# Mixing the gate and pooling groups in every prompt tile, and one small product moved by a merge block

## The chip, the cores and the metric

The program runs on all 8 cores of one Trainium2 chip. Each core works alone on its own rows; nothing is exchanged between cores. The metric is device time in microseconds (us) of the slowest core. The kernel before takes 829.17 us, the median of 3 runs (829.13 to 829.23).

## What is computed

One layer of a streaming encoder. An input row of 1024 channels is RMS-normalised and multiplied by `w_in`, which gives seven parts: `a`, `g_a`, `u`, `v`, `g_b` (512 wide each), `r_a`, `r_b` (1024 wide each).

```python
    pa = _pool_mix(a, prev_pool, pos0).reshape(B, L, N_POOL_GROUPS, POOL_GROUP)
    pa = jnp.einsum('blgc,gcd->blgd', pa, w_pool).reshape(B, L, D_POOL) * pool_scale
    y_a = (jax.nn.silu(g_a) * pa) @ w_a
    v_hat = _layernorm(v, ln_g, ln_b)
    y_b = (jax.nn.silu(g_b) * _spatial_gate(u, v_hat, w_s, b_s, sgu_chunk)) @ w_b
    merged = jax.nn.sigmoid(r_a) * y_a + jax.nn.sigmoid(r_b) * y_b
    return x + merged @ w_o, a, v_hat
```

`_pool_mix` is a trailing mean over 2, 4, 8 or 16 positions (one window for each of four channel groups of 128) minus the row itself. `_spatial_gate` mixes the positions of a 128-position chunk with one 128x128 matrix for each channel group, adds a bias and multiplies by `u`. A final RMSNorm follows. Four prompt streams of 8192 positions and 32 sample streams of 64 positions are computed.

## The kernel before

**Tiling.** A core owns 4096 prompt positions, as eight prompt tiles of 512 positions, and 256 sample positions, as one sample tile. All weights stay on the chip in bf16. Channels lie on the partitions, so a product gives 128 channels x 512 positions in one PSUM bank. There are eight banks (`NPS = 8`) and ten scratch tiles `tmp` (`NTMP = 10`), and both are taken in a ring.

**Order.** A small scheduler (`Sched`) records operations in program order. Each engine issues its own operations in that order and waits on semaphores for its inputs. So the order in which the Python functions are called is the order on TensorE, ScalarE, VectorE, GpSimd and the DMA queues.

**Stages of a prompt tile**, in TensorE's order:
- V: four groups of 8 products, layer-normalised into `n_buf` (`v_mm`, `v_norm`).
- O of the tile before: four pieces of 16 products with `Wo`. VectorE adds each half to the residual (L570), ScalarE squares and sums (L574), GpSimd makes the root, VectorE scales (L582), a DMA stores.
- Pooling groups, here A0 to A3 (`a_group`): 8 products for `a`, copied out by ScalarE (L440), and 8 for `g_a`, through SiLU on ScalarE (L444). VectorE puts 16 carried columns in front (L441), makes g+1 shifted additions (L453), the mean minus the row into `pa` (L464) and saves the last 16 columns in `carry` (L475). `a_finish` is then one product of `pa` with `w_pool` (tile `Wp`), and VectorE's L482 multiplies it with scale and SiLU into `fa`.
- Gate groups, here B0 to B3 (`gb_group`): 8 products for `g_b` with SiLU (L492) and 8 for `u`, multiplied by VectorE (L497). `z_group` is then four products of 128 columns, and VectorE's L526 and L529 make `s_bf`.
- Merge (`merge_block`, eight blocks j): 8 products `r_a`, 8 `r_b`, each through a sigmoid (L537, L540), then 4 products `Wa` x `fa`, which read all four groups of `fa`, and 4 of `Wb` x `s_bf`; VectorE multiplies and adds (L545, L549, L551).

**Where the order is set.** In the seven later prompt tiles `stage_A` runs A0 to A3 and calls `a_finish` of group g right behind group g+1; `stage_B` runs B0 to B3, calls the last `a_finish` behind B0 and each `z_group` behind the next gate group. The first prompt tile and the sample tile run together in `stage_AB`: an order written out by hand, with queues that call `z_group` one step and `a_finish` two steps after their group, and for the sample tile the mean (L464) one step after the group. What is not finished at the end of `stage_AB` is returned: the last prompt group and the last sample group. For the sample group the mean is issued in that return statement. `stage_M` gives both to merge block 0 as `mid`, where `merge_block` calls `a_finish` for them between the `r_b` products and the `Wa` products. In the sample tile GpSimd makes the shifted additions.

Of the kernel before, what the change touches and what calls it, by code (L numbers as in the profile page):

```python
# [124 lines left out]
def build_program(NT):  # L125
# [35 lines left out]
    with ExitStack() as st:  # L161
# [98 lines left out]
        def next_tmp():  # L260
            k = take("tmp", NTMP)
            return tmp[k], ("tmp", k)
# [104 lines left out]
        def win_group(t, c0):  # L367
            return group(t.T, [(win_w(kc, c0), t.hT[:, kc, :]) for kc in range(8)],
                         [("Win", c0 // 256)] + t.khT)
# [55 lines left out]
        def tv(buf, lo, hi, sample):  # L425
            if sample:
                return buf[:, 0:320].rearrange("p (s l) -> p s l", s=4)[:, :, lo:hi]
            return buf[:, lo:hi]

        def a_group(t, g):  # L430
            sl, ksl = next_tmp()
            L = 80 if t.sample else H + TP
            bank, bk = win_group(t, C_A + g * P)
            if t.sample:
                tg = tails[:, g, :].rearrange("p (s h) -> p s h", s=4)
                S.add("act", lambda e: e.activation(out=tv(sl, H, L, True), in_=bank[:, 0:TS].rearrange(
                    "p (s l) -> p s l", s=4), func=AF.Copy), [bk], [ksl])
                S.add("pool", lambda e: e.tensor_copy(out=tv(sl, 0, H, True), in_=tg), [("tails", g)], [ksl])
            else:
                S.add("act", lambda e: e.activation(out=sl[:, H:L], in_=bank[:, :], func=AF.Copy), [bk], [ksl])  # L440
                S.add("dve", lambda e: e.tensor_copy(out=sl[:, 0:H], in_=carry[:, g, :]), [("carry", g)], [ksl])  # L441
            bank2, bk2 = win_group(t, C_GA + g * P)
            sg, ksg = next_tmp()
            S.add("act", lambda e: e.activation(out=sg[:, 0:t.T], in_=bank2[:, 0:t.T], func=AF.Silu), [bk2], [ksg])  # L444
            src, ksrc = sl, ksl
            bufs = [next_tmp() for _ in range(min(g + 1, 2))]
            w = WINDOWS[g]
            eng = "pool" if t.sample else "dve"
            for i in range(g + 1):
                k = 1 << i  # L450
                lo = H - w + 2 * k
                dst, kdst = bufs[i % len(bufs)]
                S.add(eng, lambda e, dst=dst, src=src, lo=lo, k=k: e.tensor_tensor(  # L453
                    out=tv(dst, lo, L, t.sample), in0=tv(src, lo, L, t.sample), in1=tv(src, lo - k, L - k, t.sample),
                    op=ALU.add), [ksrc], [kdst])
                src, ksrc = dst, kdst
            return lambda: a_mean(t, g, w, L, sl, ksl, src, ksrc, sg, ksg)
# [21 lines left out]
        def a_finish(t, ag):  # L479
            g, pi, sg, ksg = ag  # L480
            bank, bk = group(t.T, [(Wp[:, g, :], pa[pi][:, 0:t.T])], ["Wp", ("pa", pi)])
            S.add("dve", lambda e: e.scalar_tensor_tensor(  # L482
                out=t.fa[:, g, :], in0=bank[:, 0:t.T], scalar=psc_col(g), in1=sg[:, 0:t.T],
                op0=ALU.mult, op1=ALU.mult), [bk, "cols", ksg], [t.kfa[g]])


        def gb_mm(t, g):
            return win_group(t, C_GB + g * P)

        def gb_act(t, bank, bk):  # L490
            sg, ksg = next_tmp()
            S.add("act", lambda e: e.activation(out=sg[:, 0:t.T], in_=bank[:, 0:t.T], func=AF.Silu), [bk], [ksg])  # L492
            return sg, ksg
# [7 lines left out]
        def gb_group(t, g, early):  # L501
            sg = early[(t, g)] if (t, g) in early else gb_act(t, *gb_mm(t, g))
            return gb_u(t, g, *sg)
# [179 lines left out]
        t0, t1 = tiles[0], tiles[1]  # L683
# [85 lines left out]
        early = {}  # L769
# [79 lines left out]
        def carry_in(g):  # L849
            bankh, bkh = group(H, [(win_w(kc, C_A + g * P), hTh[:, kc, :]) for kc in range(8)],  # L850
                               [("Win", g // 2), "hTh"])
            S.add("act", lambda e: e.activation(out=carry[:, g, :], in_=bankh[:, 0:H], func=AF.Copy), [bkh],
                  [("carry", g)])


        def stage_A(ts):
            pend = []
            for g in range(4):
                for t in ts:
                    if t.first:  # L860
                        carry_in(g)
                    if len(pend) == 2:
                        a_finish(*pend.pop(0))
                    ag = a_group(t, g)()
                    if len(ts) == 1 and pend:
                        a_finish(*pend.pop(0))
                    pend.append((t, ag))
            return pend

        def stage_B(ts, pend, early=(), before_z=None):  # L870
            gbs = []
            for g in range(4):
                for t in ts:
                    gg = gb_group(t, g, early)
                    if pend:
                        a_finish(*pend.pop(0))
                    if len(gbs) == len(ts):
                        if before_z is not None and g == 1 and t is ts[0]:
                            before_z()
                        z_group(*gbs.pop(0))  # L880
                    gbs.append((t, gg))
            for x in gbs:
                z_group(*x)

        def stage_AB(tp, ts, early, before_z):


            seq = [("B", tp, 0), ("B", ts, 0), ("B", tp, 1), ("A", tp, 0), ("B", ts, 1), ("A", ts, 0), ("A", tp, 1),
                   ("B", tp, 2), ("A", ts, 1), ("B", ts, 2), ("A", tp, 3), ("B", tp, 3), ("A", ts, 3), ("B", ts, 3),
                   ("A", tp, 2), ("A", ts, 2)]  # L890
            zq, aq, mq = [], [], []
            for i, (kind, t, g) in enumerate(seq):
                if kind == "A":
                    if t.first:
                        carry_in(g)
                    ag = a_group(t, g)
                    if t.sample:
                        mq.append((i + 1, t, ag))
                    else:
                        aq.append((i + 2, t, ag()))  # L900
                else:
                    zq.append((i + 1, t, gb_group(t, g, early)))
                while aq and aq[0][0] <= i:
                    a_finish(*aq.pop(0)[1:])
                while zq and zq[0][0] <= i:
                    if before_z is not None:
                        before_z()
                        before_z = None
                    z_group(*zq.pop(0)[1:])
                while mq and mq[0][0] <= i:  # L910
                    mi, mt, mean = mq.pop(0)
                    aq.append((mi + 1, mt, mean()))
                    aq.sort(key=lambda x: x[0])
            for _, t, gg in zq:
                z_group(t, gg)
            return [x[1:] for x in aq] + [(mt, mean()) for _, mt, mean in mq]

        def stage_M(t, nxt, nx, mid=(), at2=None):
            pks = []

            def scale_next():
                if pks:
                    s, pk = pks.pop(0)
                    transpose_dma(prep_scale(pk), nxt, s)
            for j in range(8):
                merge_block(t, j, mid if j == 0 else ())
                scale_next()
                if j == 2 and at2 is not None:
                    at2()
                if nx is not None and j < nxt.ns:  # L930
                    pks.append((j, prep_square(nx[j])))
            while pks:
                scale_next()
# [1 line left out]
        def load_next(t, after=()):  # L935
            return [load_x_sub(t, s, after) for s in range(t.ns)]

        pend = stage_AB(t0, t1, early, set_up)
        nx = load_next(tiles[2], [("Wb", 3)])
        dma("sp", fg_row[:, :], fg_d.partition_broadcast(P), [], ["fg_row"], "c")  # L940
        stage_M(t0, None, None, pend, late)
# [7 lines left out]
        for ti in range(2, NTT):  # L949
            t = tiles[ti]  # L950
            nxt = tiles[ti + 1] if ti + 1 < NTT else None
            for s in range(t.ns):
                v_norm(t, s, *v_mm(t, s))
            if prev is not None:
                stage_O(prev[0], prev[1], False)
            pend = stage_A([t])
            nx = load_next(nxt) if nxt is not None else None
            stage_B([t], pend)
            if t.last_prompt:
                state_rows(carry, [("carry", g) for g in range(4)], H, [(1, spp_d[:, :])])  # L960
            stage_M(t, nxt, nx)
            prev = (t, load_next(t))
        stage_O(prev[0], prev[1], True)

# [97 lines left out]
```

How the kernel before makes its waits and increments, by code:

```python
    def emit_engine(self, eng_name, eng):  # L98
        seen = {}
        for op in self.ops[eng_name]:
            for d in op.deps:
                sem, val = d.token
                if seen.get(id(sem), 0) >= val:
                    continue
                seen[id(sem)] = val
                eng.wait_ge(sem, val)
            ins = op.emit(eng)
            if op.token is not None:
                if op.is_dma:
                    ins.then_inc(op.token[0], 16)
                else:
                    ins.then_inc(op.token[0], 1)
```

## Time and profile before

| | before |
|---|---|
| median of 3 runs | 829.17 us |
| the profiled execution | 829.55 us |
| its slowest core, first to last instruction | 828.0 us |
| TensorE busy | 804.5 us (97%) |
| VectorE busy | 487.4 us (59%) |
| ScalarE busy | 274.8 us (33%) |
| GpSimd busy | 121.2 us (15%) |
| chain that ended last | TensorE 85%, VectorE 7%, issue 4%, ScalarE 2%, GpSimd 1% |

In the rows further down, times are us from the start of the core's span unless marked ns. PE is TensorE's products, PEld its weight loads, DVE is VectorE, ACT ScalarE, POOL GpSimd. L362 is the line of a helper through which most products go, so they are told apart by the tiles they read. The end of a product is modelled: a 512-column product is drawn 0.38 us long although the next begins 0.22 us after it. A wait that is printed for PE therefore begins at that modelled end.

### The profile page before, as it was taken

To read this page: it belongs to the slowest core of one execution; us is meant where nothing else is said; L and a number is where in the kernel's file an instruction comes from. 1 tells how busy PE (TensorE), PEld (TensorE's weight loads), DVE (VectorE), ACT (ScalarE), POOL (GpSimd) and SP (SyncE) were. 2 spreads that over 40 slices of the span, in tenths; PEclk is the share of its full clock that TensorE was granted. 3 is DMA by queue.
4 is the path that set the end of the run, shared out by engine and by line. 5 is a ranking of instruction groups with operands and counts; after the bars stand their busy time and mean duration, and the time that the engine had idled before them with its cause. 6 is when DMAs were issued, how large, how long until landed. Compare 5 with 4: busy or idle time off the path is not lost.

```text
span 828.0 us, 13071 instructions; the slowest of 8 cores (825.7 to 828.0 us)
## 1 busy us (share of the span) xinstructions
PE 804.5 (97%) x4043; PEld 389.2 (47%) x4043; DVE 487.4 (59%) x791; ACT 274.8 (33%) x459; POOL 121.2 (15%) x296
## 2 busy tenths in 40 slices
PE   7899899998999999999999999999999999999995
PEld 3656447544444444444444444444444444444442
DVE  4466445657555765467655856466555856476444
ACT  4442224233423323242422423242423333242222
POOL 3552302130002101120102001110103000110001
PEclk8899999999999999999999999999999999999999
DMA  8999871661041501423041502432150502320202
GB/s 206 155 151 167 172 173 35 182 206 45 8 91 56 203 2 39 116 98 106 13 123 43 179 1 39 115 113 92 24 130 37 168 1 51 103 102 2 103 1 102
DMA packets 50950, 77.68 MB, mean 94 GB/s; under 512 B 33385, under 2 KB 33385, under 8 KB 50626
## 3 DMA queue, kind: packets, MB, share of 16 engines
q1 hardware_dynamic: 46030, 62.03, 25.8%
q0 software_dynamic: 4560, 13.76, 10.6%
q10 hardware_dynamic: 292, 1.05, 0.4%
q8 instruction: 34, 0.56, 0.3%
q14 instruction: 34, 0.28, 0.1%
HBM read 64.75 MB, written 18.50 MB: 101 GB/s over the span
## 4 chain that ended last, share of the span: by engine, by line
PE 85%; DVE 7%; issue 4%; ACT 2%; POOL 1%; DMA 0%; DVEq 0%; POOLq 0%; ACTq 0%
PE ps L362 67%; PE ps L558 14%; DVE tmp L453 4%; PE ps L383 1%; PE ps L513 1%; DVE fa L482 1%; ACT junk L574 1%; POOL stats L300 1%; DVE pa L464 0%; PE ps L329 0%; PE ps L735 0%; DVE carry L475 0%; DVE xr L570 0%; DVE tmp L441 0%; DMA mg<-norm_g 0%
## 5 line engine op out<-in xcount | busy, mean ns | idle before, releaser
L362 PE MATMUL ps<-hT,Win 128*128 128x512 bf16 (+1 forms) x2304 | 491.7, 367 | 0.0
L362 PEld LDWEIGHTS ps<-hT,Win 128*128 128x128 bf16 x2304 | 223.7, 98 | 237.1 <-issue 0.6
L545 DVE TENSOR_TENSOR tmp<-ps,tmp 128x512 f32<-128x512 f32 (+1 forms) x72 | 47.6, 662 | 143.1 <-PE ps L362 137.1
L298 POOL TENSOR_SCALAR stats<-stats 128x1 f32<-128x1 f32 (+1 forms) x103 | 23.4, 227 | 634.8 <-ACT junk L308 312.9
L558 PE MATMUL ps<-Wo,mg 128*128 128x512 bf16 x512 | 111.8, 379 | 0.0
L537 ACT ACTIVATE tmp<-ps 128x512 f32<-128x512 f32 (+1 forms) x72 | 41.3, 573 | 147.1 <-PE ps L362 137.2
L558 PEld LDWEIGHTS ps<-Wo,mg 128*128 128x128 bf16 x512 | 50.0, 98 | 60.3
L570 DVE TENSOR_TENSOR xr<-ps,xr 128x512 f32<-128x512 f32 x68 | 46.8, 690 | 46.9 <-PE ps L558 43.4
L362 PE MATMUL ps<-fa,Wa 128*128 128x512 bf16 x256 | 66.6, 383 | 0.3 <-DVE fa L482 0.3
L362 PE MATMUL ps<-s_bf,Wb 128*128 128x512 bf16 x256 | 66.6, 383 | 0.0
L540 ACT ACTIVATE tmp<-ps 128x512 f32<-128x512 f32 (+1 forms) x72 | 41.2, 573 | 64.4 <-PE ps L362 64.4
L574 ACT ACTIVATE junk<-xr 128x1024 bf16<-128x1024 f32 x34 | 35.9, 1057 | 76.8 <-DVE xr L570 76.8
L453 DVE TENSOR_TENSOR tmp<-tmp 128x512 f32<-128x512 f32 (+4 forms) x80 | 55.8, 697 | 8.3
L300 POOL TENSOR_TENSOR stats<-stats,cols 128x1 f32<-128x1 f32 (+1 forms) x103 | 58.2, 565 | 15.3 <-POOL stats L298 0.2
L549 DVE TENSOR_TENSOR tmp<-ps,tmp 128x512 f32<-128x512 f32 (+1 forms) x72 | 47.6, 661 | 11.9 <-PE ps L362 7.4
L582 DVE SCALAR_TENSOR_TENSOR xr<-xr,stats,fg_row 128x1024 f32<-128x1024 f32 x34 | 43.5, 1279 | 12.4 <-POOL stats L300 12.3
L492 ACT ACTIVATE tmp<-ps 128x512 f32<-128x512 f32 (+1 forms) x36 | 20.6, 573 | 88.0 <-PE ps L362 80.9
L362 PE MATMUL ps<-Win,hT 128*128 128x512 bf16 x224 | 49.5, 379 | 0.0
L497 DVE TENSOR_TENSOR tmp<-ps,tmp 128x512 f32<-128x512 f32 (+1 forms) x36 | 23.7, 659 | 42.7 <-PE ps L362 41.0
L551 DVE TENSOR_TENSOR mg<-tmp 128x512 bf16<-128x512 f32 x64 | 44.3, 693 | 7.3 <-DVE tmp L549 1.1
L317 DVE SCALAR_TENSOR_TENSOR xn<-xr,stats,g_row 128x1024 bf16<-128x1024 f32 x33 | 42.2, 1280 | 7.7 <-POOL stats L300 4.9
L405 ACT ACTIVATE n_buf<-ps,stats 128x512 bf16<-128x512 f32 x31 | 24.0, 777 | 58.4 <-POOL stats L398 57.8
(102 smaller groups left out, 516.5 us busy)
## 6 DMA issues: line engine op xcount, KB each, us to landing
xr<-xp SPq DMA_DIRECT2D x63, 512.0 KB, 8.2
yp<-xr SPq DMA_DIRECT2D x32, 512.0 KB, 2.7
Win<-w_in POOLq DMA_DIRECT2D x18, 512.0 KB, 14.9
Wo<-w_o POOLq DMA_DIRECT2D x2, 1024.0 KB, 12.9
xr<-xs SPq DMA_DIRECT2D x3, 512.0 KB, 10.8
Wa<-w_a POOLq DMA_DIRECT2D x4, 256.0 KB, 31.3
Wb<-w_b POOLq DMA_DIRECT2D x4, 256.0 KB, 32.9
ys<-xr SPq DMA_DIRECT2D x2, 512.0 KB, 2.9
```

Of the source, the lines that this page charges most:

```text
L300: S.add("pool", lambda e: e.tensor_tensor(out=rs[0:nparts, :], in0=tt[0:nparts, :], in1=neghalf[0:nparts, :], op=ALU.pow), [ktt, "neghalf" ...
L317: S.add("dve", lambda e: e.scalar_tensor_tensor(out=xn[xi][0:nparts, :], in0=buf[0:nparts, :], scalar=rs[0:nparts, :], in1=g_row[0:nparts, ...
L362: ins = e.matmul(out=bank[:, 0:cols_n], lhsT=l, rhs=r, start=(i == 0), stop=(i == n - 1))
L453: S.add(eng, lambda e, dst=dst, src=src, lo=lo, k=k: e.tensor_tensor(out=tv(dst, lo, L, t.sample), in0=tv(src, lo, L, t.sample), in1=tv(sr ...
L537: S.add("act", lambda e: e.activation(out=sa[:, 0:T], in_=ba[:, 0:T], func=AF.Sigmoid), [ka], [ksa])
L545: S.add("dve", lambda e: e.tensor_tensor(out=sa[:, 0:T], in0=ya[:, 0:T], in1=sa[:, 0:T], op=ALU.mult), [kya, ksa], [ksa])
L549: S.add("dve", lambda e: e.tensor_tensor(out=sbt[:, 0:T], in0=yb[:, 0:T], in1=sbt[:, 0:T], op=ALU.mult), [kyb, ksb], [ksb])
L551: S.add("dve", lambda e: e.tensor_tensor(out=t.mg[:, j, :], in0=sa[:, 0:T], in1=sbt[:, 0:T], op=ALU.add), [ksa, ksb], [t.kmg[j]])
L558: ins = e.matmul(out=bank[:, :], lhsT=t.mg[:, kc, s * P:(s + 1) * P], rhs=Wo[:, h, kc, :], start=(kc == 0), stop=(kc == 7))
L570: S.add("dve", lambda e, h=h, bank=bank: e.tensor_tensor(out=xr[xk][:, h * 512:(h + 1) * 512], in0=bank[:, :], in1=xr[xk][:, h * 512:(h + ...
L574: S.add("act", lambda e: e.activation(out=junk[:, :], in_=xr[xk][:, :], func=AF.Square, accum_out=ss), [("x", xk)], [kss, "junk"])
L582: S.add("dve", lambda e: e.scalar_tensor_tensor(out=xr[xk][:, :], in0=xr[xk][:, :], scalar=rs, in1=fg_row[:, :], op0=ALU.mult, op1=ALU.mul ...
```

## The change

The stages `stage_A` and `stage_B` are gone. `stage_AB` takes the order as a list, and each of the seven later prompt tiles runs B0, A0, B1, A1, A2, B2, A3, B3. With the queues of `stage_AB` that puts `z_group` of a gate group behind the next group, and `a_finish` two groups after its own: of group 0 behind A1, of group 1 behind B2, of group 2 behind A3. What remains, `a_finish` of group 3, is returned and given to the merge, where it runs in block 0 behind the `r_b` products. The first prompt tile and the sample tile keep their order. In their first merge the sample's last `a_finish` runs in block 1 and no longer in block 0.

```diff
-        def stage_A(ts):
...
-                    ag = a_group(t, g)()
-                    if len(ts) == 1 and pend:
-                        a_finish(*pend.pop(0))
-                    pend.append((t, ag))
-            return pend
-
-        def stage_B(ts, pend, early=(), before_z=None):
...
-                    gg = gb_group(t, g, early)
-                    if pend:
-                        a_finish(*pend.pop(0))
...
-        def stage_AB(tp, ts, early, before_z):
...
+        def stage_AB(seq, early=(), before_z=None):
...
             for j in range(8):
-                merge_block(t, j, mid if j == 0 else ())
+                merge_block(t, j, [x for x in mid if (x[0] is t) == (j == 0)] if j < 2 else ())
                 scale_next()
...
-            pend = stage_A([t])
             nx = load_next(nxt) if nxt is not None else None
-            stage_B([t], pend)
+            pend = stage_AB([(k, t, g) for k, g in (("B", 0), ("A", 0), ("B", 1), ("A", 1), ("A", 2), ("B", 2),
+                                                    ("A", 3), ("B", 3))])
             if t.last_prompt:
                 state_rows(carry, [("carry", g) for g in range(4)], H, [(1, spp_d[:, :])])
-            stage_M(t, nxt, nx)
+            stage_M(t, nxt, nx, pend)
```

## Rows read from the trace of the kernel before

**Rows 1.** The page: span and TensorE's busy time (us, share, instructions).
```profile
span 828.0 us, 13071 instructions; the slowest of 8 cores (825.7 to 828.0 us)
PE 804.5 (97%) x4043; PEld 389.2 (47%) x4043; DVE 487.4 (59%) x791; ACT 274.8 (33%) x459; POOL 121.2 (15%) x296
```

**Rows 2.** Busy time by stretch: from, to, length, engines, PE clock, DMA.
```profile
core 2: us, PE busy (x) PEld busy (x) DVE busy (x) ACT busy (x) POOL busy (x), PEclk, DMA share, GB/s
168.00:212.00 44.00, 41.68 (x205) 19.20 (x204) 28.17 (x50) 13.53 (x21) 6.72 (x18) 1.00 0.32 104
304.00:352.00 48.00, 48.00 (x224) 21.73 (x223) 26.93 (x39) 16.31 (x27) 5.17 (x16) 1.00 0.26 67
366.00:396.00 30.00, 29.80 (x151) 13.92 (x150) 21.56 (x37) 9.38 (x15) 0.74 (x2) 1.00 0.36 116
```

**Rows 3.** What TensorE waited for in the whole span: total us, times, longest.
```profile
PE ps L362 <- DVE carry L475: 4.0, 8, 1.4
PE ps L362 <- DVE pa L464: 1.9, 1, 1.9
PE ps L362 <- DVE fa L482: 0.3, 1, 0.3
```

**Rows 4.** Instructions in order, the fourth prompt tile's stages A and B.
```profile
376.56 3.62 PE L362 MATMUL ps<-hT,Win 128*128 128x512 bf16 x16
378.66 0.60 ACT L440 ACTIVATE tmp<-ps 128x512 f32<-128x512 f32 x1 [1.46 <-PE ps L362]
379.60 0.17 DVE L441 COPY tmp<-carry 128x16 f32<-128x16 f32 x1
379.87 3.12 DVE L453 TENSOR_TENSOR tmp<-tmp 128x526 f32<-128x526 f32 x4
380.01 0.38 PE L362 MATMUL ps<-pa,Wp 128*128 128x512 bf16 x1
380.23 3.62 PE L362 MATMUL ps<-hT,Win 128*128 128x512 bf16 x16
383.09 0.69 DVE L464 SCALAR_TENSOR_TENSOR pa<-tmp 128x512 bf16<-128x512 f32 x1
383.78 0.75 DVE L482 SCALAR_TENSOR_TENSOR fa<-ps,cols,tmp 128x512 bf16<-128x512 f32 x1
384.04 0.38 PE L362 MATMUL ps<-pa,Wp 128*128 128x512 bf16 x1 [0.20 <-DVE carry L475]
384.44 0.68 DVE L497 TENSOR_TENSOR tmp<-ps,tmp 128x512 f32<-128x512 f32 x1
...
396.01 0.74 DVE L526 SCALAR_TENSOR_TENSOR tmp<-ps,cols,B 128x512 f32<-128x512 f32 x1
396.86 0.69 DVE L529 TENSOR_TENSOR s_bf<-tmp 128x512 bf16<-128x512 f32 x1
397.46 0.74 DVE L526 SCALAR_TENSOR_TENSOR tmp<-ps,cols,B 128x512 f32<-128x512 f32 x1
```

**Rows 5.** Instructions in order, second prompt tile: TensorE's two longest waits in stage A.
```profile
187.93 0.38 PE L362 MATMUL ps<-pa,Wp 128*128 128x512 bf16 x1 [1.43 <-DVE carry L475]
199.98 0.38 PE L362 MATMUL ps<-pa,Wp 128*128 128x512 bf16 x1 [0.88 <-DVE carry L475]
```

**Rows 6.** Instructions in order, first tiles: a `Wp` product and its L482, VectorE idle.
```profile
65.42 0.38 PE L362 MATMUL ps<-pa,Wp 128*128 128x512 bf16 x1
65.92 0.75 DVE L482 SCALAR_TENSOR_TENSOR fa<-ps,cols,tmp 128x512 bf16<-128x512 f32 x1 [0.93 <-PE ps L362]
```

**Rows 7.** Instructions in order, block 0 of the first merge.
```profile
87.94 0.38 PE L362 MATMUL ps<-pa,Wp 128*128 128x512 bf16 x1
89.50 0.42 DVE L464 SCALAR_TENSOR_TENSOR pa<-tmp 128x256 bf16<-128x256 f32 x1 [2.61 <-POOL tmp L453]
89.84 0.75 DVE L482 SCALAR_TENSOR_TENSOR fa<-ps,cols,tmp 128x512 bf16<-128x512 f32 x1
90.18 0.27 PE L362 MATMUL ps<-pa,Wp 128*128 128x256 bf16 x1 [1.85 <-DVE pa L464]
90.73 1.83 PE L362 MATMUL ps<-fa,Wa 128*128 128x512 bf16 x4 [0.29 <-DVE fa L482]
94.07 3.69 PE L362 MATMUL ps<-hT,Win 128*128 128x512 bf16 x16
98.80 0.69 DVE L545 TENSOR_TENSOR tmp<-ps,tmp 128x512 f32<-128x512 f32 x1 [2.73 <-PE ps L362]
```

**Rows 8.** Busy time by stretch, columns as in the second group, around that block.
```profile
88.00:89.00 1.00, 0.32 (x2) 0.00 (x0) 0.00 (x0) 0.99 (x3) 0.86 (x2) 1.00 0.98 172
92.00:93.00 1.00, 1.00 (x4) 0.38 (x3) 0.26 (x1) 0.00 (x0) 1.00 (x2) 0.50 1.03 186
```

More of the change, by code:

```diff
@@ L853, in carry_in @@
                   [("carry", g)])
-        def stage_A(ts):
[L857 to L862, printed above, removed]
-                        a_finish(*pend.pop(0))
-                    ag = a_group(t, g)()
-                    if len(ts) == 1 and pend:
-                        a_finish(*pend.pop(0))
-                    pend.append((t, ag))
-            return pend
-        def stage_B(ts, pend, early=(), before_z=None):
-            gbs = []
-            for g in range(4):
-                for t in ts:
-                    gg = gb_group(t, g, early)
-                    if pend:
[L876 to L883, printed above, removed]
-        def stage_AB(tp, ts, early, before_z):
-            seq = [("B", tp, 0), ("B", ts, 0), ("B", tp, 1), ("A", tp, 0), ("B", ts, 1), ("A", ts, 0), ("A", tp, 1),
-                   ("B", tp, 2), ("A", ts, 1), ("B", ts, 2), ("A", tp, 3), ("B", tp, 3), ("A", ts, 3), ("B", ts, 3),
-                   ("A", tp, 2), ("A", ts, 2)]
+        def stage_AB(seq, early=(), before_z=None):
             zq, aq, mq = [], [], []
@@ L936, in load_next @@
             return [load_x_sub(t, s, after) for s in range(t.ns)]
-        pend = stage_AB(t0, t1, early, set_up)
+        pend = stage_AB([("B", t0, 0), ("B", t1, 0), ("B", t0, 1), ("A", t0, 0), ("B", t1, 1), ("A", t1, 0),
+                         ("A", t0, 1), ("B", t0, 2), ("A", t1, 1), ("B", t1, 2), ("A", t0, 3), ("B", t0, 3),
+                         ("A", t1, 3), ("B", t1, 3), ("A", t0, 2), ("A", t1, 2)], early, set_up)
         nx = load_next(tiles[2], [("Wb", 3)])
```

## The prediction

> **What bounds the kernel now.** I read the busy times first: TensorE is busy for 804.5 of 828.0 us, so only a removed or added hole in its stream moves the end [rows 1]. The busy times by stretch say where holes can be. Merge and V of a tile fill 48.00 of 48.00 us; the stretch that the change reorders (the pooling stage A and gate stage B) is the one with holes, 0.20 us in an ordinary tile and 2.3 us around the second prompt tile [rows 2]. VectorE has 21.56 us of work in those 30 us, so it has room on average, but not evenly: all pooling work sits in the first half.
>
> The list of TensorE's waits prices the whole opportunity. Eight waits, 4.0 us in all, are `Wp` products that came too early for VectorE's pooling chain (the row names the carry copy L475; the product reads `pa`, written by L464 just ahead of it) [rows 3]. Two of them, 1.43 and 0.88 us, are in the second prompt tile, right behind the backlog that the sample's output stage leaves [rows 5]; the other six, one for each tile after it, are of the kind at 384.04: the `Wp` product of group 3, due behind B0, waits for group 3's chain of four additions [rows 4]. A printed wait starts at the modelled end, 0.38 us after a product's start, while the array takes the next product after 0.216 us (A3's 16 products and one `Wp` fill 376.56 to 380.23, 3.67 us for 17 [rows 4]). So each wait really costs 0.16 us more: 4.0 + 8 x 0.16 = **5.3 us**. For the wait of rows 4: the 16 products from 380.23 should end at 383.68, `Wp` started at 384.04, 0.36 us against 0.20 printed.
>
> **Part 1, the mixed order in seven tiles: what it removes.** I follow one tile, with A3's first product as time 0 and offsets from [rows 4]. ScalarE's copy L440 ends at 2.70, L441 starts at 2.8, the additions at 3.07, L464 at 6.29 (383.09 - 379.87 = 3.22 later) and is done at about 7.0. Its `Wp` product is due only after B3, `z` of B3 and the first two merge groups, at 11.0. The other three are covered better: `pa` of group 0 has the whole of B1 and A1, that of group 1 all of A2 and B2; for group 2 the chain of three additions ends about 6.2 after A2's first product and `Wp` is due 10.6 after it. The backlog of the second tile is met in the same way: ScalarE is late there, but the first `Wp` comes two groups (7 us) later than before, more than the 1.6 us that it lacked. So all eight waits go: **-5.3 us**. No product is added or taken away, and the A and B stages issue no DMA, so the loads keep their place in SyncE's queue between the stores before and the transposes behind. The rings hold: eight banks and ten `tmp` later each earlier reader is through; the nearest is the SiLU of A2 reusing group 0's tile, some 1.5 us after its L482.
>
> **Part 1: what it adds.** Before, the last `a_finish` stood behind B0, and more than 10 us of products ran between it and the first `Wa` product. Now it stands directly in front of that `Wa` group, and the group reads all of `fa`. On TensorE's queue come `Wp`, then four `Wa` products that wait for the L482 of this same `Wp`, and behind them everything else (`Wb`, the next block). Nothing covers the round trip. Its price from rows: `Wp` start to L482 start, VectorE being idle, 65.42 to 65.92 = 0.50 us [rows 6]; L482 start to `Wa` start, 89.84 to 90.73 = 0.89 us [rows 7]. Together 1.39 us, of which 0.216 is `Wp`'s own work: **1.17 us of hole per tile**, seven tiles, **+8.2 us**. Both parts were seen at one place; the bounds are 0.9 us (L482 alone, 0.75 us, plus the 0.14 us from its end to `Wa`, with no start-up at all) and 1.5 us (VectorE late by 0.3).
>
> Is VectorE free at that moment? After A3's chain: L482 of group 2 at 6.98, then `z` of B2 at 7.6 and 8.5, `u` of B3 at 9.1, `z` of B3 at 9.7 and 10.5 (steps of 0.60 to 0.85 from 396.01, 396.86, 397.46 [rows 4]), free at 11.1. L482 of group 3 can start at 11.0 + 0.5 = 11.5. It is just in time, by 0.4 us. In the last tile the state transposes stand between and only add slack.
>
> **Part 2, the first merge.** It looks like the place for a gain: TensorE idles from 88.16 (87.94 + 0.216) to 90.73 with one small product inside, and then runs at a granted clock of 0.50, the 1.2 GHz level, until 94.07 [rows 7, 8]. But what holds `Wa` there is not the sample's `Wp`. `Wa` waits for `fa` of the prompt, whose L482 stands on VectorE behind the sample's L464, and L464 waits until 89.50 for GpSimd. The return statement that issues this L464 is not changed, so VectorE's queue is the same up to that L482, and `Wa` starts at 90.73 as before. The moved product ran inside the hole for nothing; in block 1 its 256 columns cost 0.11 us (half of 0.216). Its L482 (0.48 us) fits in the 2.73 us for which VectorE waits before L545 of block 1 [rows 7]. Cost **+0.1 us**; bounds: below nothing is excluded, since the hole only grows; the upper end is 0.5 us, if the clock comes back later by the time between the dropped product and `Wa` (90.73 - 90.18).
>
> **Sum:** -5.3 + 8.2 + 0.1 = **+3.0 us**. The profiled execution, 829.55 us with a span of 828.0, would become about 832.5 with a span of 831.0; against the median of 829.17, the forecast is **832.2 us**.
>
> **Rivals.** (a) **Every new hole drops the clock.** The first merge shows it: 2.4 us of hole, then eight products from 90.73 to 94.07, 3.34 us where 1.73 were due, so 1.6 us more [rows 7, 8]. Were each new hole of 1.2 us to do this, 7 x 1.6 = 11.3 us come on top: 843.5 us. Against it: the second tile had a hole of 1.6 us and another of 1.05 us and its clock stayed at 1.00 [rows 2, 5]. The Trainium skill, TensorE: Matmul & The Clock Gate, section "What's actually happening", says the array is throttled by default and only activity releases it, which makes any idle stretch suspect; by that rule this rival would come true, by the rows it would not. 3%.
>
> (b) **The round trip is mostly covered**, so that the removal of the waits wins. It decides at (5.3 - 0.1) / 7 = 0.75 us per tile: below that the kernel is faster. With none of it left the time is 829.17 - 5.3 + 0.1 = 824.0 us. For it: TensorE has other ready products (`Wb`). Against it: they are behind the waiting group in one queue, and at 384.04 TensorE stood at a waiting `Wp` product although the products of B1 behind it needed nothing that was late [rows 4]. 6%.
>
> (c) **The hole is 0.75 to 1.0 us**: +0.1 to +1.6 us, 829.2 to 830.8, no change that can be told. The L482 alone takes 0.75 us, so this needs nearly free hand-overs. 8%.
>
> (d) **The first merge does gain**, as it would if the sample's L464 no longer stood ahead of the prompt's L482: `Wa` would start 0.50 + 0.89 us after 87.94, at 89.33, and save 1.4 us and perhaps the clock's 1.6: 829.2 to 830.8. The code keeps that order, so 3%.
>
> (e) **The mixing does not remove the waits** because VectorE falls behind at another `Wp` or bank. 0.7 us left per tile gives 832.2 + 4.9 = 837. Margins above are 4 us for `Wp`, only 0.4 us for group 3's L482. 3%.
>
> **How the numbers follow.** The forecast has the remaining 77%. Its own range: seven times the bounds of 0.9 and 1.5 us around 1.17, which is -1.9 and +2.3, and +0.4 for the clock: 830.3 to 834.9. Both ends at once in all tiles is unlikely, as the two hand-overs are each read from a row and repeat exactly, so I take 830.4 to 834.0. It leaves out (a), (b), (e) and most of (d), and holds most of (c)'s upper part. A difference below 0.2% (1.7 us, so 830.8) is about what a measurement of this kernel can't tell from none. Slower by more than that: the forecast, (a) and (e), 0.83. Within: (c), (d), and the lowest end of the forecast, 0.11. Faster: 0.06.
>
> **What would show it.** The list of waits should have no `Wp` product waiting on L464 or L475 in the later tiles, and a new entry, TensorE waiting for `fa` L482, 8 times, each near 1.39 - 0.38 = 1.0 us, 7 us and a little in all. The stretch of merge and V would no longer be full, 46.9 of 48 us, and A and B full. In the first merge `Wa` should start 2.8 us after the prompt's `Wp`, as before, and the clock should fall there and nowhere in the later tiles. The forecast is wrong if `Wa` follows `Wp` by less than 1 us, or if `Wp` still waits.

## The result and the profile after

The changed kernel takes 831.44 us (median of 10 runs) against 829.20 us for the kernel before, measured beside it. The ratio is 1.0025 with a 95% interval of 1.0016 to 1.0034, so it is slower by 1.3 to 2.8 us. Three of these twenty runs fell into a slower state (up to 986.7 us); the ratio is taken from the other seventeen. The forecast was 832.2 us, within 830.4 to 834.0: direction and range were right, and the rise was over-estimated (3.0 us for 2.2).

The first view is the list of what TensorE waited for in the kernel after, in the columns of [rows 3].

```profile
span 830.1 us, 13094 instructions; the slowest of 8 cores (825.7 to 830.2 us)
PE ps L362 <- DVE fa L482: 9.5, 8, 2.5
PE ps L342 <- DVE xn L317: 6.1, 4, 2.9
```

The eight waits of `Wp` products on L475 and the wait on L464 that stood in [rows 3] are gone. TensorE waits eight times for L482 where it waited once: 2.5 us in the first merge (in place of the 1.9 us for L464 and the 0.3 us for L482 there) and 1.0 us in each of the seven later tiles. The second view is the first merge block of a later prompt tile after the change, in order of time; it answers to [rows 4].

```profile
386.81 3.62 PE L362 MATMUL ps<-hT,Win 128*128 128x512 bf16 x16
393.01 0.69 DVE L464 SCALAR_TENSOR_TENSOR pa<-tmp 128x512 bf16<-128x512 f32 x1
397.25 0.69 DVE L529 TENSOR_TENSOR s_bf<-tmp 128x512 bf16<-128x512 f32 x1
397.84 0.38 PE L362 MATMUL ps<-pa,Wp 128*128 128x512 bf16 x1
398.32 0.75 DVE L482 SCALAR_TENSOR_TENSOR fa<-ps,cols,tmp 128x512 bf16<-128x512 f32 x1 [0.38 <-PE ps L362]
399.22 1.02 PE L362 MATMUL ps<-fa,Wa 128*128 128x512 bf16 x4 [1.00 <-DVE fa L482]
```

`pa` (L464) is ready four microseconds early, so `Wp` starts on time. Then `Wp` starts at 397.84, L482 at 398.32, `Wa` at 399.22: 0.48 and 0.90 us, where 0.50 and 0.89 were read before. The hole is 1.38 - 0.216 = 1.16 us. The third view is busy time by stretch, columns as in [rows 2]: pooling and gates, then merge and V.

```profile
365.00:395.00 30.00, 30.00 (x152) 14.09 (x151) 21.02 (x36) 9.60 (x15) 0.87 (x3) 1.00 0.34 122
394.60:443.60 49.00, 47.99 (x223) 21.64 (x222) 27.79 (x40) 15.76 (x27) 4.95 (x14) 1.00 0.23 65
```

The holes have moved from one stretch to the other: A and B are now full, the merge has one printed microsecond open. In the first merge, block 0 and the start of block 1 read (it answers to [rows 7]):

```profile
88.02 0.38 PE L362 MATMUL ps<-pa,Wp 128*128 128x512 bf16 x1
89.57 0.42 DVE L464 SCALAR_TENSOR_TENSOR pa<-tmp 128x256 bf16<-128x256 f32 x1 [2.61 <-POOL tmp L453]
89.91 0.75 DVE L482 SCALAR_TENSOR_TENSOR fa<-ps,cols,tmp 128x512 bf16<-128x512 f32 x1
90.91 1.87 PE L362 MATMUL ps<-fa,Wa 128*128 128x512 bf16 x4 [2.51 <-DVE fa L482]
94.26 3.62 PE L362 MATMUL ps<-hT,Win 128*128 128x512 bf16 x16
97.71 0.27 PE L362 MATMUL ps<-pa,Wp 128*128 128x256 bf16 x1
```

`Wa` starts 2.89 us after the prompt's `Wp`, where it was 2.79. The sample's product left the hole, and the hole did not shrink but grew by 0.1 us: from the start of L482 to `Wa` it is now 1.00 us (89.91 to 90.91), where it was 0.89. This is so on all eight cores (2.89 to 2.90 us, and 2.78 to 2.79 before). Why the hand-over is longer without the small product ahead of it is open.

**Where the difference lies.** I cut the span of each core at two marks: the state transposes of the first merge (near 104 us) and the modelled end of the last product. Between the marks the kernel before takes 714.8 to 714.9 us on every core, the kernel after 717.6 us on five and up to 717.8 us on the others: **+2.7 us**. From the last product's end to the end of the span the kernel before takes 8.6 to 8.7 us on every core, the kernel after 7.7 to 7.9: **-0.9 us**, though no instruction of that part was changed. The stretch ahead of the first mark can't be compared as a whole, as it varies from core to core by 2.3 us before and 4.4 us after. Within it, from the prompt's `Wp` in the first merge to the mark, the moved product shows: with the clock up all the way it is 15.09 us on two cores of the kernel after, and 14.87 to 14.88 us on three cores of two kernels of the experiments that have the product in block 0: **+0.2 us**, 0.11 for the product in block 1 and 0.1 for the longer hole. So 2.7 + 0.2 - 0.9 = 2.0 us is what the traces explain of a measured 2.2 (1.3 to 2.8).

### The profile page after: what moved, and what is told of

Same layout as the page of the kernel before. It is cut to its first block, busy times and chain, and to the rows that moved or that the text cites. A ratio compares the mean times of both kernels' runs of the same rounds, so it can differ in the third digit from the quotient of the medians.

```text
span 830.1 us, 13094 instructions; the slowest of 8 cores (825.7 to 830.2 us)
## 1 busy us (share of the span) xinstructions
PE 803.6 (97%) x4043; PEld 389.8 (47%) x4043; DVE 487.9 (59%) x791; ACT 276.2 (33%) x459; POOL 122.8 (15%) x296
## 4 chain that ended last, share of the span: by engine, by line
PE 94%; DVE 2%; issue 1%; ACT 1%; POOL 1%; DMA 0%; POOLq 0%; DVEq 0%; ACTq 0%
PE ps L362 77%; PE ps L558 14%; PE ps L383 1%; PE ps L513 1%; DVE fa L482 1%; PE ps L735 0%; DMA mg<-norm_g 0%; PE ps L329 0%; PE ps L342 0%; DVE xn L317 0%; DVE tmp L453 0%; POOL stats L300 0%; ACT junk L308 0%; POOL tmp L453 0%; PE ps L650 0%
## 5 line engine op out<-in xcount | busy, mean ns | idle before, releaser
L545 DVE TENSOR_TENSOR tmp<-ps,tmp 128x512 f32<-128x512 f32 (+1 forms) x72 | 47.6, 661 | 141.5 <-PE ps L362 136.7
L537 ACT ACTIVATE tmp<-ps 128x512 f32<-128x512 f32 (+1 forms) x72 | 41.3, 574 | 157.3 <-PE ps L362 146.0
L540 ACT ACTIVATE tmp<-ps 128x512 f32<-128x512 f32 (+1 forms) x72 | 41.3, 573 | 63.8 <-PE ps L362 63.8
L549 DVE TENSOR_TENSOR tmp<-ps,tmp 128x512 f32<-128x512 f32 (+1 forms) x72 | 47.6, 661 | 12.1 <-PE ps L362 12.0
L362 PEld LDWEIGHTS ps<-fa,Wa 128*128 128x128 bf16 x256 | 24.6, 98 | 41.8 <-issue 13.8
L440 ACT ACTIVATE tmp<-ps 128x512 f32<-128x512 f32 x32 | 19.1, 597 | 66.6 <-PE ps L362 55.8
```

What stands on the lines that cost most here:

```text
L362: ins = e.matmul(out=bank[:, 0:cols_n], lhsT=l, rhs=r, start=(i == 0), stop=(i == n - 1))
L537: S.add("act", lambda e: e.activation(out=sa[:, 0:T], in_=ba[:, 0:T], func=AF.Sigmoid), [ka], [ksa])
L540: S.add("act", lambda e: e.activation(out=sbt[:, 0:T], in_=bb[:, 0:T], func=AF.Sigmoid), [kb], [ksb])
L545: S.add("dve", lambda e: e.tensor_tensor(out=sa[:, 0:T], in0=ya[:, 0:T], in1=sa[:, 0:T], op=ALU.mult), [kya, ksa], [ksa])
L549: S.add("dve", lambda e: e.tensor_tensor(out=sbt[:, 0:T], in0=yb[:, 0:T], in1=sbt[:, 0:T], op=ALU.mult), [kyb, ksb], [ksb])
```

## Experiments

Each was measured beside the kernel before, which took 828.92 us for the first four and 829.26 us for the last four, and 829.20 us beside the changed kernel. So a difference between an experiment and the changed kernel's 831.44 us carries 0.1 to 0.3 us of difference between these three series.

### Covering the last product, ahead of the last z

```diff
+            if len({x[1] for x in seq}) == 1:
+                while aq:
+                    a_finish(*aq.pop(0)[1:])
             for _, t, gg in zq:
                 z_group(t, gg)
```

> The changed kernel, but in the seven later tiles the Wp product of group 3 (and with it L482) is issued right behind B3, ahead of the last z products, instead of in front of the first Wa products of the merge. Theory (the added 1.17 us per tile is the uncovered round trip Wp, L482, Wa): the list of TensorE's waits loses its seven entries of 1.0 us on L482 in the later tiles, keeps the one of the first merge, and the time falls by 7 x 1.17 = 8.2 us from 831.4 to about 823.3 us. pa of group 3 is ready 7.15 us after A3's first product by the changed kernel's trace and Wp is due at 7.34, so Wp should not wait. Rival (the loss came from something else in the mixed order, such as VectorE or ScalarE falling behind or bank reuse): the waits move elsewhere and the time stays within 2 us of 831. The end of the run can move by 0.9 us either way, for a cause outside this part.

Measured: 823.06 us, ratio to the kernel before 0.9929 (0.9914 to 0.9943). All that TensorE still waits for on L482 is the first merge:

```profile
PE ps L362 <- DVE fa L482: 2.5, 1, 2.5
```

The fall of 8.4 us from 831.44 (8.1 with each taken against its own kernel before) is the seven round trips (8.2). Between the two marks this kernel takes 709.4 to 709.5 us on every core, 8.1 less than the changed one and 5.4 less than the kernel before. So the order that the change introduces is itself good once its last `a_finish` is covered, 5.9 us faster than the kernel before; the place of that `a_finish` turned it into a loss. The rival is out.

### Covering it behind the last z

```diff
             for _, t, gg in zq:
                 z_group(t, gg)
+            if len({x[1] for x in seq}) == 1:
+                while aq:
+                    a_finish(*aq.pop(0)[1:])
```

> As the kernel that issues the Wp product of group 3 ahead of the last z products, but behind them. TensorE then still has the 16 products of the first merge block (3.45 us) between Wp and Wa, three times the round trip. If only TensorE's order counts, this removes the whole 1.17 us per tile as well: 823.3 us. Theory: VectorE's queue counts too. L482 then stands behind the u product's L497 and the last L526 and L529, VectorE is free for it 11.04 us after A3's first product, Wa starts 0.89 us later at 11.93, and is due at 11.23: 0.7 us of hole remains per tile, printed as seven waits of about 0.5 us, and the time is 831.4 - 7 x 0.47 = about 828.1 us.

Measured: 827.78 us, ratio 0.9986 (0.9976 to 0.9995). VectorE and TensorE at the same place of the tile, in order of time:

```profile
392.74 0.38 PE L362 MATMUL ps<-pa,Wp 128*128 128x512 bf16 x1
394.77 0.74 DVE L526 SCALAR_TENSOR_TENSOR tmp<-ps,cols,B 128x512 f32<-128x512 f32 x1
395.62 0.69 DVE L529 TENSOR_TENSOR s_bf<-tmp 128x512 bf16<-128x512 f32 x1
396.23 0.74 DVE L482 SCALAR_TENSOR_TENSOR fa<-ps,cols,tmp 128x512 bf16<-128x512 f32 x1
397.12 1.02 PE L362 MATMUL ps<-fa,Wa 128*128 128x512 bf16 x4 [0.54 <-DVE fa L482]
```

A `Wp` product two groups early brings little when its L482 stands behind B3's L497 and both operations of the last z on VectorE: L482 starts back to back behind L529, and `Wa` follows 0.89 us later. The one swap of `Wp` against the last z is worth 4.7 us (827.78 - 823.06). In the kernel with `Wp` ahead of z, VectorE and `Wa` at this place read:

```profile
393.12 0.74 DVE L482 SCALAR_TENSOR_TENSOR fa<-ps,cols,tmp 128x512 bf16<-128x512 f32 x1
393.78 0.74 DVE L526 SCALAR_TENSOR_TENSOR tmp<-ps,cols,B 128x512 f32<-128x512 f32 x1
394.62 0.69 DVE L529 TENSOR_TENSOR s_bf<-tmp 128x512 bf16<-128x512 f32 x1
394.76 1.03 PE L362 MATMUL ps<-fa,Wa 128*128 128x512 bf16 x4
```

### Only the late finish, in the old order

```diff
-            stage_B([t], pend)
+            stage_B([t], [])
...
-            stage_M(t, nxt, nx)
+            stage_M(t, nxt, nx, pend)
```

> The kernel before with one edit: its last Wp product (group 3) is not issued behind B0 but handed to merge block 0, in front of the Wa products, as the changed kernel does; the order A0 to A3, B0 to B3 stays. Theory: each of the seven tiles gains the hole of 1.17 us (8.2 us), and the waits of group 3's Wp go (the six of 0.36 to 0.72 us and the 1.05 us in the second tile, 3.8 us in all), while the first wait of the second tile (1.6 us) stays: 829.2 + 8.2 - 3.8 = 833.6 us. Rival (the mixing of the groups, not the place of the last a_finish, costs the time): near 825.4 us, as only the waits go.

In this kernel the last L482 of each later tile reads its SiLU from a scratch tile that the ring has meanwhile handed to the last z, so `fa` of group 3 is computed from other data; the instructions and their waits are those intended, and the time is read as that.

Measured: 833.54 us, ratio 1.0055 (1.0038 to 1.0072).

```profile
PE ps L362 <- DVE fa L482: 7.4, 8, 1.1
PE ps L362 <- DVE pa L464: 1.9, 1, 1.9
```

Seven waits of 1.0 to 1.1 us on L482 and 0.3 in the first merge. The time is within 0.1 us of the one worked out, without any mixing, and the rival (825.4) is out.

### The sample's mean behind the prompt's L482

```diff
-            return [x[1:] for x in aq] + [(mt, mean()) for _, mt, mean in mq]
+            return [x[1:] for x in aq] + [(mt, mean) for _, mt, mean in mq]
...
             for x in mid:
                 a_finish(*x)
+            if then is not None:
+                then()
...
```

(`then` calls the sample's mean in block 0; its `a_finish` stays in block 1.)

> The changed kernel, but in the first merge the mean of the sample's last pooling group (L464 on VectorE, which waits for GpSimd) is issued behind the L482 of the prompt's last group instead of ahead of it; the product and L482 of the sample stay in block 1. Theory (the first Wa is held by the prompt's L482 behind that L464): Wa starts 0.50 + 0.89 = 1.39 us after the prompt's Wp product instead of 2.9 us, so 1.5 us less, and the granted clock no longer falls there on any core (1.6 us less where it fell): 831.4 - 3.1 = 828.3 us on cores that had the fall. Rival (Wa is held by the sample's chain on GpSimd or by the sigmoids): Wa still starts 2.9 us after Wp and the time stays at 831.4.

Measured: 828.36 us, ratio 0.9992 (0.9983 to 1.0002), 3.1 us less than the changed kernel (2.8 with each taken against its own kernel before). In order of time in the first merge:

```profile
86.97 0.38 PE L362 MATMUL ps<-pa,Wp 128*128 128x512 bf16 x1
87.53 0.75 DVE L482 SCALAR_TENSOR_TENSOR fa<-ps,cols,tmp 128x512 bf16<-128x512 f32 x1 [1.61 <-PE ps L362]
88.53 0.42 DVE L464 SCALAR_TENSOR_TENSOR pa<-tmp 128x256 bf16<-128x256 f32 x1 [0.25 <-POOL tmp L453]
88.53 1.02 PE L362 MATMUL ps<-fa,Wa 128*128 128x512 bf16 x4 [1.18 <-ACT tmp L540]
```

`Wa` starts 1.56 us after `Wp` (expected 1.39, both hand-overs 0.06 and 0.11 us longer than in [rows 6, 7]) instead of 2.89, and its four products take 1.02 us as drawn, full clock: the granted clock fell on none of the eight cores. The wait is put down to ScalarE's L540, which ended at 88.37; L482 ended at 88.28, so the two were due together. From the prompt's `Wp` to the first mark it takes 13.75 us on all eight cores, where the changed kernel takes 15.09 us with the clock up and 16.5 to 16.8 us on the cores where it fell: 1.3 us are the hole and 1.4 to 1.7 us the clock. The block was held by VectorE's queue, not by the sample's product.

### The second part undone

```diff
-                merge_block(t, j, [x for x in mid if (x[0] is t) == (j == 0)] if j < 2 else ())
+                merge_block(t, j, mid if j == 0 else ())
```

> The changed kernel with only its second part undone: in the first merge both the prompt's and the sample's last a_finish run in block 0 again. Theory (the moved product was hidden in the hole, and costs 0.11 us in block 1): the first Wa still starts 2.9 us after the prompt's Wp product, and the time is 0.1 us less than the changed kernel's 831.4, so 831.3 us, which no measurement tells from it. Rival (dropping the small product from the hole is what lets the clock stay up there on some cores, or the move saved something): with the product back in the hole the clock falls on all eight cores, and the time rises by up to 0.5 us.

Measured: 831.89 us, ratio 1.0033 (1.0021 to 1.0046), 0.45 us above the changed kernel and not 0.1 below. The two are not distinguished by their intervals. The trace says where to look: between the two marks it takes 717.58 us on every core, as the changed kernel does on most, but its tail, the part behind the last product, is back at 8.6 to 8.7 us. `Wa` starts 2.79 us after `Wp`, as in the kernel before and not 2.9 us as expected:

```profile
88.82 0.38 PE L362 MATMUL ps<-pa,Wp 128*128 128x512 bf16 x1
91.05 0.27 PE L362 MATMUL ps<-pa,Wp 128*128 128x256 bf16 x1 [1.85 <-DVE pa L464]
91.61 1.86 PE L362 MATMUL ps<-fa,Wa 128*128 128x512 bf16 x4 [0.29 <-DVE fa L482]
```

So undoing the second part gives back 0.2 us in the first merge, twice what was expected of it. The clock stayed up on two of the eight cores with the product inside the hole, as it did on two without it, so the rival's reason is out too. What raised the time, by the traces, is the tail, tested next.

### One more instruction on VectorE

```diff
         S.add("dve", lambda e: e.memset(neghalf, -0.5), [], ["neghalf"])
+        S.add("dve", lambda e: e.memset(cols[:, 15:16], 0.0), [], ["spare"])
```

> The changed kernel with one more instruction on VectorE, a one-column memset at the start, which nothing reads. From the end of the last product to the end of the span the kernel before and the one with only the late finish take 8.65 us on every core, the changed kernel and the others 7.7 us; in the former a code fetch of 8192 bytes runs 1.3 us ahead of the last store's last packet, in the latter 1.7 us behind it, and VectorE has 1980 instructions in the former and 1979 in the latter. Theory (the fetch follows VectorE's instruction count and delays one engine's share of the last store): with 1980 again the tail is 8.65 us on all cores and the time 831.4 + 0.9 = 832.3 us. Rival (the tail depends on something else): tail 7.7 us, time 831.4 to 831.5.

Measured: 832.05 us, ratio 1.0040 (1.0025 to 1.0054), 0.6 us above the changed kernel. The intervals of the two overlap, so it is the traces that show the difference. The tail is 8.60 to 8.69 us on all eight cores, where the changed kernel has 7.68 to 7.90. A code fetch is here a packet on a DMA queue of the kind `instruction`, which no line of the kernel issues. The DMA of the last microseconds (GB/s in 40 equal slices; queue, packets, MB, share; and line, KB, us from issue to landing), first of this kernel, from 826 to 830 us:

```profile
GB/s 0 0 0 0 0 0 0 0 0 0 41 492 410 328 410 532 287 410 369 451 492 287 410 287 0 0 0 41 0 0 41 0 41 0 0 0 0 0 0 0
q1 hardware_dynamic: 144, 0.52, 33.1%
q14 instruction: 1, 0.01, 0.5%
yp<-xr SPq DMA_DIRECT2D x1, 512.0 KB, 3.6
```

then of the changed kernel from 826 to 830.2 us, which has the last two stores but no code fetch:

```profile
GB/s 546 273 429 546 195 507 156 0 0 0 0 0 0 0 0 0 0 0 39 429 312 351 585 312 351 585 234 429 546 273 390 156 0 0 0 0 0 0 0 0
q1 hardware_dynamic: 228, 0.80, 46.9%
yp<-xr SPq DMA_DIRECT2D x1, 512.0 KB, 2.6
```

With the fetch inside, the store's last packets come singly (the slices of 41 GB/s) after all others are through; without it there are no such stragglers. In the kernel before, the last store takes 3.6 us as well, beside one code fetch. One unused instruction makes it 1.0 us longer. That the count of instructions decides this is shown; that the fetch is what delays the store is argued from their times. The Trainium skill, DMA: Bandwidth & Descriptors, section "Queues, rings and completion order", lists row 14 as the runtime's own, for refill among others; this trace fits it, with one packet of 8192 bytes of the kind `instruction` on q14 in the tail of this kernel, and none in that of the changed one.

### Half a cover

```diff
-            bb, kb = win_group(t, C_RB + j * P)
...
+                for k0 in (0, 4):
...
+                    S.add("pe", part, [("Win", (C_RB + j * P) // 256)] + t.khT, [kb])
+                    if k0 == 0:
+                        for x in mid:
+                            a_finish(*x)
...
```

> The changed kernel, but in merge block 0 of the seven later tiles the Wp product of group 3 is issued in the middle of the eight r_b products, so that four of them (0.86 us) lie between Wp and Wa. Theory (a hole of 1.17 us that cover shortens one for one): 0.31 us of hole per tile, and 831.4 - 7 x 0.86 = 825.4 us. VectorE is free for this L482 only 11.04 us after A3's first product, while Wp now starts at 10.15 and could start L482 at 10.65; so the L482 starts 0.39 us late, the hole is 0.70 us and the time 831.4 - 7 x 0.47 = 828.1 us, if VectorE's queue counts as it did for the Wp product behind the last z. The two differ by 2.7 us; I expect the second.

Measured: 827.97 us, ratio 0.9987 (0.9977 to 0.9997), on the second value and 2.6 us off the first.

```profile
397.20 0.38 PE L362 MATMUL ps<-pa,Wp 128*128 128x512 bf16 x1
398.09 0.75 DVE L482 SCALAR_TENSOR_TENSOR fa<-ps,cols,tmp 128x512 bf16<-128x512 f32 x1
398.98 1.02 PE L362 MATMUL ps<-fa,Wa 128*128 128x512 bf16 x4 [0.54 <-DVE fa L482]
```

L482 could have started 0.5 us after 397.20 and starts 0.89 after it, since VectorE was busy. Moving `Wp` earlier took 0.46 us off each tile's wait (1.00 to 0.54), then VectorE's queue was the bound, as with `Wp` behind the last z: between the two marks the two kernels take 714.2 and 714.3 us.

### All three covers

```diff
+            for x in mid:
+                a_finish(*x)
+            if then is not None:
+                then()
             bb, kb = win_group(t, C_RB + j * P)
             sbt, ksb = next_tmp()
             S.add("act", lambda e: e.activation(out=sbt[:, 0:T], in_=bb[:, 0:T], func=AF.Sigmoid), [kb], [ksb])
-            for x in mid:
-                a_finish(*x)
-            if then is not None:
-                then()
```

(shown against the kernel of the fourth experiment, and with the edit of the first)

> Three edits on the changed kernel together: the Wp product of group 3 is issued ahead of the last z products in the seven later tiles; in the first merge the sample's last L464 is issued behind the prompt's L482; and in the merge the remaining a_finish calls run between the r_a and the r_b products, so that 8 products (1.73 us) lie between the prompt's Wp and the first Wa. Theory (the three costs add, as they lie in different places): 823.1 us measured for the first edit, less 3.1 for the second, less the remaining round trip of 1.17 us in the first merge: 818.8 us, and the list of TensorE's waits has no entry on L482 at all. Rival (VectorE's queue makes a new wait in the first merge): one wait on L482 of up to 1 us stays, 820 us.

Measured: 818.76 us, ratio 0.9873 (0.9858 to 0.9889): 10.5 us faster than the kernel before and 12.7 us faster than the changed one. No wait on L482 is left in the list. In the first merge:

```profile
86.05 0.38 PE L362 MATMUL ps<-pa,Wp 128*128 128x512 bf16 x1
86.64 0.75 DVE L482 SCALAR_TENSOR_TENSOR fa<-ps,cols,tmp 128x512 bf16<-128x512 f32 x1
87.99 1.03 PE L362 MATMUL ps<-fa,Wa 128*128 128x512 bf16 x4
89.34 0.43 DVE L464 SCALAR_TENSOR_TENSOR pa<-tmp 128x256 bf16<-128x256 f32 x1 [1.95 <-POOL tmp L453]
```

`Wa` starts 1.94 us after `Wp` with nothing waited for: `Wp`'s own 0.216 and eight products of 0.216 lie between. The costs add (8.4 + 3.1 + 1.17 = 12.7), as they should if each is a hole of its own.

## Why the prediction was right, and where it was off

- **The eight `Wp` waits go, -5.3 us.** Right. The list of waits after has none of them, and the stretch of A and B that was read is full. With the new hole covered, the kernel takes 5.4 us less between the marks than the kernel before.
- **The uncovered round trip, 1.17 us per tile, +8.2 us.** Right, 1.16 measured in place, 8.1 us for seven. Taking it away gave -8.4 us by the times and -8.1 us between the marks, adding it alone to the old order gave 833.54 for 833.6 worked out. The two hand-overs had been read at a single place each and held to 0.02 us in the later tiles; they do not "repeat exactly" everywhere, as the prediction took them to: in the fourth experiment they were 0.17 us longer together.
- **VectorE is free 0.4 us ahead of the last L482.** Right: L529's step of about 0.6 us from 397.25 leaves it free at 397.85, and L482 waited 0.38 us for `Wp`. This margin, a side remark in the prediction, decided two experiments: both earlier places of `Wp` that left VectorE's order alone stopped at 828 us.
- **The first merge is held by the sample's L464, so moving the product gives nothing, +0.1 us.** The mechanism was right, shown by moving L464 instead: -3.1 us. The size was 0.2 us. The product costs its 0.11 us in block 1 (`Wp` and `Wa` at 97.71 and 97.82), but `Wa` of block 0 did not start "as before": it starts 0.1 us later after `Wp`. The times alone could not show this, the traces do. For the same reason the wait on L482 is 9.5 us in all and not "7 us and a little": the first merge's whole wait now stands under that name.
- **The sum of +3.0 us.** Too high by 0.8. Two marks in the span leave +2.7 for the tiles where 5.3 and 8.2 give 2.9: an error of 0.2 in the two terms, and the first merge was 0.1 too low. Without the end of the run the forecast would have been 0.1 us off (831.44 + 0.9 = 832.3); that the range also covered an effect nobody had counted is luck. The term that failed is one that was not there: I took the part behind the last product as unchanged because no operation in it was. It got 0.9 us shorter, since the change leaves VectorE with one instruction fewer (1979 instead of 1980, waits included) and the code fetch that used to fall into the last store now comes after it. One added instruction brought the 0.9 us back on all eight cores. The kernel with the second part undone has 1980 instructions and the long tail as well. So that edit, a loss of 0.2 us where it was made, is what shortened the tail. The rest, 0.2 us, is within the interval. One bound among the rivals was also added up wrongly: a hole of 1.0 us in (c) gives 7.0 - 5.3 + 0.1 = +1.8 us, 831.0 us, and not 830.8.
- **The clock rival** needed every hole to cost clock. It did not: the stretch with the 1.16 us hole shows a granted 1.00, and so do all later tiles up to the last product on all eight cores. The sentence on the throttled default says nothing of how much idle it takes, so "by that rule this rival would come true" did not follow from it. In the first merge TensorE is idle for 2.7 us after the change and for 2.0 and 0.4 us around the small product before it. The clock fell to the 1.2 GHz level there on 6 of 8 cores after the change and 8 of 8 before; over the eight kernels that have such a stall on 54 of 64 cores, with the small product inside (21 of 24) or without (33 of 40). Where the hole was 1.3 us (the fourth experiment) it fell on none of 8 cores, and on none of 8 where there was no hole (the last). These are five microseconds near the start of the first `Wa`, on core 0 of the changed kernel, where the clock did not fall, and on core 1, where it did (the granted clock stands behind POOL's busy time):

```profile
88.26:93.26 5.00, 4.50 (x21) 2.08 (x22) 2.32 (x4) 0.60 (x1) 4.65 (x4) 1.00 0.84 128
90.41:95.41 5.00, 4.50 (x14) 1.73 (x15) 1.63 (x3) 0.00 (x0) 4.46 (x4) 0.66 0.71 120
```

## What to carry to other kernels

Before you move a product, ask what will wait for it in its new place: look for the last product of a chain that must go through another engine and back, and keep work for the length of that round trip (here 1.4 us) between it and its reader. The cover has to hold on both queues: a product issued early helps only if the operation that reads it is also early on its own engine, so put the chain that others wait for ahead of the chain that nobody waits for yet. And when a wait is named after one producer, check which earlier instruction held that producer's queue, as the L464 in front of L482.

## What the runs showed of the hardware

- **One instruction more can lengthen the end by a microsecond.** Four kernels with 1980 VectorE instructions have a tail of 8.6 to 8.7 us and one 8192-byte code fetch 1.3 us ahead of the last store's last packet; the six others, with 1979, have 7.6 to 8.0 us and their fetch behind it. So it is on all eight cores of each. The last store takes 3.6 instead of 2.6 us. Differences of under 1 us between two kernels can come from this alone. Whether the fetch itself costs the microsecond, and why 8192 bytes would, was not tried.
- **The same hole does not always drop the clock.** 2.7 us of idle dropped it on 33 of 40 cores, and a fall costs 1.4 to 1.7 us (16.5 to 16.8 us instead of 15.09 us from `Wp` to the first mark), so cores with the same program differ by that much. 1.3 us of idle dropped it on none of 8 cores, and 1.16 us in seven tiles on none of 8.
- **A hand-over between engines is not one number.** From the start of a 512-column product to the VectorE operation that reads it: 0.48 us in a later tile, 0.50 in the first tiles, 0.56 in the first merge. From the start of that operation to the product that reads its result: 0.89 to 0.90 us in the later tiles, 0.89 in the first merge with the small product just ahead, and 1.00 there without it. What makes the difference was not tried.
